# Second mixer: HGRN's first three attention steps move between the last inverse levels, RG-LRU's scan behind them

## The edit

The lists are cut differently: the jobs of `between` at 8, 9 and 10 become HGRN's `same 0`, `span 1` and `span 2`, and RG-LRU's last job (`lru 5`, the scan) goes from n = 7 to n = 10. The three HGRN steps leave `STEPS`. In each engine's program the step function is defined ahead of the inverses, and `between` calls it for those jobs.

```diff
-                 ("lru", 4), ("attend", 0), ("attend", 1), ("attend", 2), ("turn", 3), ("attend", 3), ("lru", 5)]
-        aside_at = lambda n: ASIDE[3 * n:3 * n + 3] if n < 2 * LATEST else ASIDE[3 * n:]
+                 ("lru", 4), ("attend", 0), ("attend", 1), ("attend", 2), ("turn", 3), ("attend", 3)]
+
+        LATE_ASIDE = {2 * LATEST - 2: [("same", 0)], 2 * LATEST - 1: [("span", 1)], 2 * LATEST: [("span", 2), ("lru", 5)]}
+        aside_at = lambda n: ASIDE[3 * n:3 * n + 3] + LATE_ASIDE.get(n, [])
...
-        STEPS = [("known", 0), ("same", 0), ("solve", 0), ("span", 1), ("use", 0), ("span", 2),
+        STEPS = [("known", 0), ("solve", 0), ("use", 0),
                  ("known", 1), ("square", 0), ("out", (0, 0)), ("solve", 1), ("unit", 0), ("span", 4), ("use", 1), ("span", 8),
...
             def between(e, n):
                 for job in aside_at(n):
-                    aside(*job)
+                    (step_tensor if job[0] in ("same", "span") else aside)(*job)
```

More of the change, by code:

```diff
@@ L2472, in aside @@
                     m.then_inc(product.step("attend", h), 1)
-            def between(e, n):
-                for job in aside_at(n):
-                    aside(*job)
[L2478 to L2488, removed]
             def step_tensor(name, c):
@@ L2564, in step_tensor, with between @@
                     out_part(e, M2, OUT_ORDER, k, t, (lambda: turn_tensor(e, M2, 0, True)) if t and k == 3 else None)
+            def between(e, n):
+                for job in aside_at(n):
+                    (step_tensor if job[0] in ("same", "span") else aside)(*job)
+            inverses_tensor(e, M2, m2_systems(), 64, 8, LEVELS[:6], WORK8, between)
+            for t in range(NT):
+                columns_tensor(e, (M2, "ya_turned", t), ya, t, 0, 2, product, (2, 3), m2_made.at("ya_columns", t), [m2_made.at("ya", 3)])
+            for c in range(4):
+                pb = open_bank(("av", c), (0, 1), m2_moved.at("A_v", c), [m2_made.at("A", 1, 1), m2_moved.at("nat", "v", 1)])
+                for h in range(4):
+                    m = T.matmul(pb[0:64, 64 * h:64 * h + 64], Ak[0:64, c // 2, 4 * (c % 2) + h, :], natv[0:64, c, 64 * h:64 * h + 64], start=True, stop=True)
+                m.then_inc(product.step("A_v", c), 1)
+            pb = open_bank(("bonus",), (5,), m2_made.at("bonus"), [m2_made.at("bonus_products")])
+            T.matmul(pb, C("half"), flat(t1), start=True, stop=True).then_inc(product.step("bonus"), 1)
             for step in STEPS:
@@ L2651, in aside @@
                     S.copy(a_PT[:, h], bank("turn", h)[:, 0:384].rearrange("p (a b) -> p a b", a=3)).then_inc(moved.step("a_turned", h), 1)
[L2653 to L2666, removed]
             def step_scalar(name, c):
@@ L2688, in step_scalar, with between @@
                     S.activation(yb_sq[:, c], per_head(bank("yb", c)[:, 0:256]), ACT.Square).then_inc(hg_moved.step("yb_squares", c), 1)
+            def between(e, n):
+                for job in aside_at(n):
+                    (step_scalar if job[0] in ("same", "span") else aside)(*job)
+            inverses_scalar(e, M2, m2_systems(), 64, 8, LEVELS[:6], between)
+            for c in range(4):
+                e.wait_ge(*product.at("A_v", c))
+                if c == 0:
+                    for s in range(2):
+                        e.wait_ge(*inv_updated.at(M2, s, "xt", LATEST))
+                S.copy(av[0:64, c, :], bank("av", c)[0:64, 0:256]).then_inc(moved.step("A_v", c), 1)
+            e.wait_ge(*m2_made.at("yd"))
+            S.copy(mixT[:, 6:8, :], yd).then_inc(hg_moved.step("yd_columns"), 1)
             for step in STEPS:
@@ L2790, in aside @@
                     m.then_inc(made.step("ya", h), 1)
[L2792 to L2807, removed]
             heads64 = lambda v: v.unsqueeze(2).to_broadcast([64, 4, 64])
@@ L2887, in step_vector, with between @@
                     V.tensor_tensor(mixT[:, 2:4, P * c:P * c + P], bank(name, c)[:, 0:256].rearrange("p (j n) -> p j n", j=2), gbT[:, :, P * c:P * c + P], MUL).then_inc(hg_made.step("yb", c), 1)
+            def between(e, n):
+                for job in aside_at(n):
+                    (step_vector if job[0] in ("same", "span") else aside)(*job)
+            inverses_vector(e, M2, m2_systems(), 64, 8, LEVELS[:6], between)
+            for j in range(2):
+                m = V.scalar_tensor_tensor(t1[:, j, :], rT[:, j, :], vec("rwkv_r_k_2", j), k2[:, j, :], MUL, MUL)
+            m.then_inc(made.step("bonus_products"), 1)
+            for t in range(NT):
+                e.wait_ge(*product.at(M2, "ya_turned", t))
+                V.tensor_copy(mixT[:, 0:2, P * t:P * t + P], bank("ya_turned", t)[:, 0:256].rearrange("p (j n) -> p j n", j=2)).then_inc(made.step("ya_columns", t), 1)
+            e.wait_ge(*product.at("bonus"))
+            V.tensor_tensor(t1, halves(bank("bonus")), vT, MUL).then_inc(made.step("bonus"), 1)
+            for j in range(2):
+                m = V.tensor_scalar(gbT[:, j, :], gbT[:, j, :], vec("hgrn_norm_2", j), None, MUL)
+            m.then_inc(hg_made.step("gained"), 1)
             for step in STEPS:
@@ L2920, in aside @@
                     G.tensor_tensor(gi, gi, conv, MUL).then_inc(scaled.step("lru_scaled"), 1)
[L2922 to L2927, removed]
             def step_pool(name, c):
@@ L2939, in step_pool, with between @@
                     G.tensor_tensor(yb_var[:, c], yb_var[:, c], minus_half[:, 0:4], ALU.pow).then_inc(hg_scaled.step("yb_root", c), 1)
+            def between(e, n):
+                for job in aside_at(n):
+                    (step_pool if job[0] in ("same", "span") else aside)(*job)
+            inverses_pool(e, M2, m2_systems(), 64, 8, LEVELS[:6], between)
+            G.memset(ST, 0.0).then_inc(scaled.step("ST_clear"), 1)
             for step in STEPS:
```

## The program it belongs to

```python
proj = (rms_norm_2(x, norm_mix_pre) @ w_in)
ya = chunk_attention(qa, ka, va, rel_bias)
yb = hgrn2(qb, fb, ib, gb, lb, norm)       # S_t = diag(f_t) S_{t-1} + (1-f_t) outer i_t ; o_t = S_t^T q_t
yc = rwkv7(pc, ...)                        # delta rule: state*w + (state @ -kk)(kk*a) + v k
yd = rglru(xd, gd, ...)                    # h_t = a_t h_{t-1} + b_t, times gelu(gd)
x = x + rms_norm_2(concat([ya, yb, yc, yd]) @ w_out, norm_mix_post)
ff = square(relu(rms_norm_2(x, norm_mlp_pre) @ mlp_w1)) @ mlp_w2
x = x + rms_norm_2(ff, norm_mlp_post)
```

## Where the time went without the edit

| what | value |
|---|---|
| time, median of 3 runs | 1891.1 us (1884.91 to 1893.7) |
| profiled execution, own time | 1886.81 us |
| its span | 1885.0 us |
| TensorE busy | 1819.4 us (97%) |
| VectorE busy | 1124.6 us (60%) |
| ScalarE busy | 903.2 us (48%) |
| mean granted TensorE clock | 0.99 of full |
| chain that ended last, share of TensorE | 83% |

### Profiler output for the unedited kernel

One profiled execution on the slowest core, in us unless ns is written; L12 is line 12 of the kernel. 1 busy time (PEld: TensorE's weight loads), 2 busy tenths in 40 slices (PEclk: granted clock), 3 DMA queues, 4 the chain that ended last, 5 costly groups with the idle time before them and its releaser, 6 DMA issues.

```text
span 1885.0 us, 27219 instructions
## 1 busy us (share of the span) xinstructions
PE 1819.4 (97%) x11562; PEld 1591.6 (84%) x11562; DVE 1124.6 (60%) x1576; ACT 903.2 (48%) x1330; POOL 250.6 (13%) x207
## 2 busy tenths in 40 slices
PE   6999999999999999999999999999999999999998
PEld 5888899998688888888889999598888888758887
DVE  4677584543577666766774555557666342467665
ACT  5556565351456554555574343255544244225442
POOL 0000026431000000000013642000000021220000
PEclk9999999999999999999999999999999999799999
DMA  9664543323527564766343322437656442116551
GB/s 331 204 199 139 154 155 87 96 68 123 201 92 232 182 198 147 237 199 198 114 157 112 112 68 91 145 112 235 198 182 190 130 128 68 34 63 222 196 185 61
DMA packets 210819, 284.90 MB, mean 151 GB/s; under 512 B 7897, under 2 KB 186250, under 8 KB 210570
## 3 DMA queue, kind: packets, MB, share of 16 engines
q1 hardware_dynamic: 210697, 283.15, 47.0%
HBM read 282.09 MB, written 1.05 MB: 150 GB/s over the span
## 4 chain that ended last, share of the span: by engine, by line
PE 83%; DVE 9%; ACT 4%; issue 2%; POOL 1%; DMA 1%; SPq 0%; DVEq 0%; POOLq 0%; ACTq 0%
PE psum L978 18%; PE psum L491 11%; PE psum L493 11%; PE psum L492 11%; PE psum L980 8%; PE psum L1453 3%; PE psum L1383 3%; PE psum L1399 3%; DVE weights_lo L435 3%; PE psum L1488 2%; PE psum L1388 1%; DVE arena L2064 1%; PE psum L977 1%; ACT weights_hi L428 1%; PE psum L1467 1%
## 5 line engine op out<-in xcount | busy, mean ns | idle before, releaser
L978 PE MATMUL psum<-x_hi_lo,weights_hi 128*128 128x512 f32 x1504 | 526.4, 398 | 1.4 <-DVE arena L1121 1.4
L435 DVE TENSOR_TENSOR weights_lo<-weight_ring,weights_hi 128x2048 fp32r<-128x2048 f32 x192 | 434.2, 2290 | 144.4 <-ACT weights_hi L428 144.4
L428 ACT CAST weights_hi<-weight_ring 128x2048 fp32r<-128x2048 f32 x192 | 359.7, 1906 | 28.0 <-DVE xnT L2202 10.3
L980 PE MATMUL psum<-x_hi_lo,weights_lo 128*128 128x256 f32 x1316 | 369.2, 281 | 0.0
L978 PEld LDWEIGHTS psum<-x_hi_lo,weights_hi 128*128 128x128 f32 x1504 | 273.9, 188 | 55.1 <-DVE arena L1121 2.4
L980 PEld LDWEIGHTS psum<-x_hi_lo,weights_lo 128*128 128x128 f32 x1316 | 248.6, 189 | 7.4
L984 ACT COPY arena<-psum 128x256 f32<-128x256 f32 x188 | 69.4, 373 | 274.6 <-PE psum L978 274.1
L491 PE MATMUL psum<-weights_hi,h_hi_lo 128*128 128x512 f32 x480 | 187.9, 391 | 1.7 <-DVE h_hi_lo L3047 1.1
L493 PE MATMUL psum<-weights_hi,h_hi_lo 128*128 128x512 f32 x480 | 186.9, 389 | 0.0
L492 PE MATMUL psum<-weights_lo,h_hi_lo 128*128 128x512 f32 x480 | 186.8, 389 | 0.0
L492 PE MATMUL psum<-weights_lo,x_hi_lo 128*128 128x256 f32 (+1 forms) x544 | 161.6, 297 | 0.0
(11 more groups left out here) (485 smaller groups left out, 3448.9 us busy)
## 6 DMA issues: line engine op xcount, KB each, us to landing
weight_ring<-in_ffn_gate SPq DMA_DIRECT2D x44, 1024.0 KB, 5.4
weight_ring<-in_ffn_up SPq DMA_DIRECT2D x44, 1024.0 KB, 5.4
weight_ring<-in_ffn_down SPq DMA_DIRECT2D x44, 1024.0 KB, 5.1
weight_ring<-in_w_in SPq DMA_DIRECT2D x44, 1024.0 KB, 5.8
weight_ring<-in_mlp_w SPq DMA_DIRECT2D x32, 1024.0 KB, 5.6
weight_ring<-in_w_out SPq DMA_DIRECT2D x12, 1024.0 KB, 5.0
weight_ring<-in_xattn_k SPq DMA_DIRECT2D x8, 1024.0 KB, 5.4
weight_ring<-in_xattn_v SPq DMA_DIRECT2D x8, 1024.0 KB, 5.4
```

The costliest lines, as they stand in the source:

```text
L428: e.op.copy(hi_of(key), ring_t[:, slot_of(key), :]).then_inc(hi_cut.step(key), 1)
L435: e.op.tensor_tensor(w_lo[:, slot_of(key), :], ring_t[:, slot_of(key), :], hi_of(key).bitcast(F32), SUB).then_inc(lo_cut.step(key), 1)
L978: m = T.matmul(psum[:, b, :], part(0, k), flat(x_hl[:, k]), start=k == 0, stop=k == KD - 1)
L980: T.matmul(psum[:, b, 256:512], part(1, k), x_hl[:, k, 0, :], start=False, stop=False)
```

## Expected

TensorE, at half its clock, was taken to bound the kernel where the change acts. Removing 0.85 us idle, adding 5.4, regaining 3.9 and perhaps losing 0.8 was netted to about 1 us lost; forecast 1889 us, range 1880 to 1896.

## On the chip

Change in run time: +0.28%.

The kernel after takes 1894.23 us (median of 20 runs, 1888.8 to 1901.35) against 1889.86 us (20 runs, 1882.15 to 1894.64): a ratio of 1.0028, 95% interval 1.0017 to 1.0038. The profiled execution took 1892.16 us, its span is 1890.3 us, and its mean granted clock is 0.987 (0.990 before).

What follows compares the result with a forecast made beforehand.

Steps and rivals of the forecast that it cites:

- The clock falls near the fifth level's product: Near 1614.1 us, while the fifth level's products run, TensorE's clock still falls, for about the same 20 us.
- The idle time of 0.85 us ahead of the sixth level: TensorE's idle gap of about 0.85 us after the fifth level, held by RG-LRU's scan and its product, is removed.
- Three score products: Ahead of the delta rule's first chunk, three products of 1.81 us each at the lower clock add 5.4 us.
- Some 3.9 us come back in the first chunk: From first to second "known" product, 10.95 us shrinks to about 7 without HGRN's products and VectorE's masks.
- may cost 0.8 more: VectorE has masks, scan and bonus ahead of the first right-hand side, which may add 0.8 us.
- The sum: The gains and costs from the inverse levels through the first chunk net to about 1 us lost.
- The third given to an earlier return of the clock: Filled TensorE gaps bring the higher clock back sooner, winning 5 to 8 us through to the end; chance a third.
- the 0.5% that had a chance of 0.78: Whole kernel's time changes by no more than 0.5% either way; chance 0.78.

## Looking back

### Why the prediction was wrong in its direction

The main cause of the slower time is VectorE's queue. The moved HGRN steps put their masks and decays, and the moved scan put itself, ahead of the bonus's operands on VectorE, and GpSimd's additions run at the same time and slow what reads two operands from the on-chip memory SBUF. TensorE's next product, the bonus product, waits for those operands: it stood idle for 3.12 us where it did not wait before. With scan and operands taken ahead on VectorE, to a place where nothing waits for them, and nothing on TensorE put elsewhere, the kernel took 1890.1 us, a ratio to the kernel before of 1.0007 (0.9992 to 1.0022) instead of 1.0028 (1.0017 to 1.0038). The stretch from the start of the fifth inverse level's product to the delta rule's second `known` product, 30.6 us before and 38.0 us after the change, then took 32.9 us. Of the 5.1 us won back, 3.2 lie ahead of the bonus product, which is the wait; the others lie behind it, where less of the time ran at the lower clock. The stretch, with one trace for each kernel, is the clearer evidence; the intervals of the two ratios still overlap. With the masks, decays and additions of the moved steps mostly left out, the wait was 0.31 us and the stretch 33.7 us, though the ratio of 1.0013 (0.9998 to 1.0028) decides nothing. With the scan alone put back the ratio was 1.0012 (1.0002 to 1.0022), with the scan alone moved 0.9997 (0.9984 to 1.0011): the scan is seen to hurt only behind HGRN's masks.

Point by point:

- The clock falls near the fifth level's product whatever the change does, for some 20 us: right. In the changed kernel it was down from about 1609.2 to 1629.6 us.
- The idle time of 0.85 us ahead of the sixth level goes: wrong. A gap of 0.77 us stays, ahead of the first score product. The profile gives the level's subtraction as its releaser; the likely reason is the score products' fixed PSUM banks, one of which the level's product still held. No run tested that.
- Three score products cost 5.4 us at the lower clock: nearly right, they took 2.08, 1.92 and 2.06 us in the chain of waits, 6.1 in all. The row of 1.81 us that was taken for the lower clock ran from 1633.11 to 1634.92, and that level was left near 1634.5, so a part of it ran at the higher one.
- Some 3.9 us come back in the first chunk, once HGRN's products and masks are gone from it: right at full clock. It took 7.2 us, in a run with three more products ahead of the bonus product, against 10.95 before, so 3.7 came back. In the changed kernel's trace, where the clock was low, it took 10.0: only 1.0 came back.
- VectorE's masks, scan and bonus ahead of the first right-hand side "may cost 0.8 more": this is the step that failed. The wait came earlier, at the bonus product, and was 3.12 us. The prediction gives no working for the 0.8; the only row of the scan that it had was one of 1.26 us with GpSimd idle, and beside GpSimd's additions the scan took 3.00.
- The sum: its terms, 5.4 - 0.85 - 3.9 + 0.8, give 1.45 us lost and not about 1.
- Not forecast: in the changed kernel's trace the clock falls a second time, from about 1633 to 1650 us. A second fall is not tied to the gap, since it came near 1638.2 with the wait ahead of the bonus product gone; nor to HGRN's products being moved, since with the scan alone moved the clock fell again from about 1634.4 to 1637.6 and from 1668.6 to 1678.8 us.
- The third given to an earlier return of the clock fell: the first low stretch lasted about 20.4 us, as before. That third seems to have drawn the forecast to 1889 us, 2 us under the 1891.1 us known then, while the sum itself said that time is lost. The measured 1894.2 us lies inside the range of 1880 to 1896 and within the 0.5% that had a chance of 0.78, but on the slower side.

How much of the 5 us is the second fall is only roughly known. As the lower level is half the full clock, the time at it is 2 x (1 - clock) x time; over all runs, with one slope for all kernels, a microsecond of it goes with 0.35 us. At equal low-clock time (47 us) the kernel before takes 1889.6 and 1890.0 us in two sets of runs, the changed kernel 1892.3, with the scan put back 1891.1, with the masks cut 1890.6, with scan and operands early 1890.5, with the scan alone moved 1889.9, with the added products 1893.6. So some 2.5 us are lost at the same clock, of which 1.8 go when scan and operands are early; the rest goes with more low-clock time (55 us on average, 48 and 52 in the two sets before). The clock is listed to 0.001, which is nearly 4 us of low-clock time from one listed value to the next. What brings the second fall on stays open.

### What to carry to other kernels

Before work is moved into the gaps of one engine, follow what it drags along on the others: here three products fitted TensorE well enough, but their masks lengthened a VectorE queue that TensorE's very next product stood behind. In an engine that works in program order, ask what the next consumer elsewhere waits for, and put that ahead of the moved work. And price an instruction by a row in which its neighbours do what they will do at the new place: the scan was 1.26 us beside an idle GpSimd and 3.00 us beside one that adds.

### What the runs showed of the hardware

- A VectorE scan of 128x256 with two operands in SBUF took 0.67 us with GpSimd idle and 1.39 and 1.68 us beside GpSimd's additions; two 128x256 scalar-tensor-tensors took 2.53 us beside them instead of 0.88. A 64x512 subtraction that reads one operand from PSUM took 0.67 us in the midst of such an addition, as long as without one. The Trainium skill, "GPSIMD Engine Reference", section Specifications, lists the SBUF interfaces as shared with VectorE, with contention for VectorE instructions with two SBUF inputs. The traces agree.
- TensorE stayed at the lower of its two clock levels for about 20 us while it was busy most of the time, before the change (4.00 of 4.00 us from 1616 to 1620, at 0.50) and after it (5.23 of 6.00 us from 1610 to 1616, at 0.50). The Trainium skill, "TensorE: Matmul & The Clock Gate", Part 1, says that activity releases the throttle; here a high busy share in the records did not do so for that long.
- The kernel before is no single time: 29 of its runs, taken together, lie in groups near 1886 us (clock 0.990 or 0.991), 1890 us (0.987 or 0.988) and 1893 us (0.984 or 0.985). A trace of one run is one of these.
